# One packed start and a last gate computed by pairs of chunks, in a two-layer decoder trunk on eight cores

### Which function is being tuned?

```
for i in 0, 1:
    hn = rmsnorm(h, norm_mix[i])
    h += mixer_i(hn)          # 0: forgetting + stick-breaking attention, 1: windowed attention with sinks
    h += swiglu(rmsnorm(h, norm_ffn[i]))
    gate = sigmoid(rmsnorm(h, norm_ple[i]) @ ple_w_gate[i])     # 1024 x 1024
    h += gate * (p[i] @ ple_w_proj[i])                          # 256 x 1024
return rmsnorm(h, norm_final)
```

### Which lines change?

1. **One packed input at the start.** Gains, the first chunk's weights and x come as one tensor, `first`, in four transfers (`load_first`): the first has the gains, two slices of weights and two of x, each other one two and two. Rows are 6432 and 6208 bytes. `scale_first` scales two slices each time, between the residues. ScalarE no longer waits for a gains transfer there; the seven scales are loaded once more into `gains` behind chunk 3. The `spin` has 14 products. h is filled in four copies as x lands, and the first q and k wait for them. Chunk 4's load no longer waits for the V projection, whose weights left that slot.
2. **The embedding of layer 1 with tokens on rows.** `project_embedding(kt)` puts columns 0 to 511 into rows 0 to 63 and 512 to 1023 into rows 64 to 127; ScalarE copies the bank once; `turn_embedding` is gone.
3. **The gate by pairs.** `gate_pair(k)` computes two chunks side by side (their order in the stream is changed for it), each accumulating all slices in its own 64 rows. h is turned to tokens on rows with `ident`. The sigmoid reads PSUM with r as its scale. Everything to the end is `[128, 512]`: no turn, no spread of r; square sums come from ScalarE's accumulator. The final gain is an input of 256 KB with tokens on rows, loaded ahead of the last four chunks.

```
-            sp.dma_start(w_first[:, :, :], t["w_first"]).then_inc(w0_in, 16)
-            sp.dma_start(gains[:, :], t["gains"]).then_inc(gains_in, 16)
-            load_x(0) ... load_x(3)
+            def load_first(i):
+                cols = slice(N_GAINS + i * N_FIRST if i else 0, N_GAINS + (i + 1) * N_FIRST)
+                sp.dma_start(start_in[:, cols], t["first"][:, cols]).then_inc(x_in[i], 16)
+            for i in range(4):
+                load_first(i)
             load(1)
             load(2)
             load(3)
+            sp.dma_start(gains[:, :], t["first"][:, 0:N_GAINS]).then_inc(gains_in, 16)
...
             for n in range(10, N_ALL):
+                if n == N_ALL - 4:
+                    sp.wait_ge(pv1_ready, NKV)
+                    sp.dma_start(gain_end[:, :], t["gain_end"]).then_inc(gain_end_in, 16)
                 load(n)
...
+            for i in range(4):                                     # GpSimd, ahead of factor(0)
+                pool.wait_ge(x_in[i], 16)
+                ins = pool.tensor_copy(h[:, 2 * i:2 * i + 2, :], windows[:, i, :, SEQ - KEPT:SEQ])
+            ins.then_inc(kept_done, 1)
...
-            pool.tensor_copy(h[:, :, :], x_win[:, :, SEQ - KEPT:SEQ]).then_inc(kept_done, 1)
...
             for k in range(2):                                     # ScalarE
-                act.wait_ge(h_done, 5 * KT + 4 * k + 4)
-                act.activation(sq1[:, 4 * k:4 * k + 4, :], h[...], ACT.Square).then_inc(sq_done, 1)
+                cols = slice(CW * k, CW * (k + 1))
+                act.wait_ge(pair_ready, k + 1)
+                act.wait_ge(r_done, 6)
+                act.activation(ple1_t[:, cols], ps[:, PAIR_BANKS[k], 0:CW], ACT.Sigmoid, scale=r_col[:, 20:21]).then_inc(sig_done[1], 1)
+                act.wait_ge(end_done, k + 1)
+                act.activation(sq_end[:, cols], h_end[:, cols], ACT.Square, accum_out=ssum_end[:, k:k + 1]).then_inc(sq_done, 1)
...
             for i in range(4):                                     # VectorE
+                scale_first(i)
                 window_low(2 * i)
                 window_low(2 * i + 1)
...
-                for k in range(24):
+                for k in range(14):
                     pe.matmul(ps[:, 2, 0:P], ones[:, :], ones[:, :], start=True, stop=True)
...
                 own(K_OUT + c, N_OUT[1] + c, ...)
                 if c == 0:
-                    turn_embedding()
+                    pe.wait_ge(e_done[1], 1)
...
-            for c in range(KT // 2):
-                own(K_GATE + c, ...); square_sums(5); turn_own(...); spread_factor(5)
+            gate_pair(0)
+            square_sums(5)
+            pe.wait_ge(h_done, 5 * KT)
+            for m in range(KT // 2):
+                for side in range(2):
+                    ins = pe.matmul(ps[OWN * side:OWN * (side + 1), H_TURN_BANK, m * P:(m + 1) * P], h[:, 4 * side + m, OFF[1]:KEPT], ident[:, :],
+                                    start=True, stop=True, skip_group_check=True)
+            ins.then_inc(h_turned, 1)
+            gate_pair(1)
             square_sums(6)
-            spread_factor(6)
```

More of the change, by code:

```diff
@@ L128, in raw_before @@
 def raw_before(n):
-    for k in range(n - 1, -1, -1):
+    for k in range(n - 1, 0, -1):
         if raw_slot(k) == raw_slot(n):
@@ L190, in hybrid_trunk @@
     den = small[:, 96:104]
+    ssum_end = small[:, 104:106]
     h = at("h", [P, KT, KEPT], F32, 97)
@@ L1457, in square_sums @@
                                             skip_group_check=True)
-                else:
+                elif v < 6:
                     for kt in range(KT):
                         pe.wait_ge(sq_done, 3 + 2 * (v - 4) + kt // 4 + 1)
-                        ins = pe.matmul(ps[0:tile, bank, 0:1], sq1[:, kt, :], ones[:, 0:1], start=kt == 0, stop=kt == KT - 1)
+                        for r0 in range(0, tile, OWN):
+                            ins = pe.matmul(ps[r0:r0 + OWN, bank, 0:1], sq1[:, kt, :], ones[:, 0:1], start=kt == 0, stop=kt == KT - 1,
+                                            skip_group_check=True)
+                else:
+                    for k in range(2):
+                        pe.wait_ge(sq_done, 3 + 2 * (v - 4) + k + 1)
+                        for r0 in (0, OWN):
+                            ins = pe.matmul(ps[r0:r0 + OWN, bank, 0:1], two_eyes[:, :], ssum_end[:, k:k + 1], start=k == 0, stop=k == 1,
+                                            skip_group_check=True)
                 ins.then_inc(ssq_ready, 1)
@@ L1826, in younger_values1, with project_embedding @@
                 product_own(V1_BANKS[1], N_V1, lambda kt: kt * CW, CW, lambda kt: x3[:, kt, P:KEPT], range(KT)).then_inc(v1_ready, 1)
-            def project_embedding(half):
+            def project_embedding(kt):
                 weights(N_EMB[1])
                 pe.wait_ge(p_in[1], 16)
-                ins = product_own(EMB1_BANKS[half], N_EMB[1], lambda kt: kt * DM + half * 512, 512, lambda kt: ple_in[1][:, kt, :], range(2))
-                if half:
+                for side in range(2):
+                    c0 = kt * DM + side * 512
+                    ins = pe.matmul(ps[OWN * side:OWN * (side + 1), EMB1_BANK, :], ple_in[1][:, kt, :], w_raw[raw_slot(N_EMB[1])][:, c0:c0 + 512],
+                                    start=kt == 0, stop=kt == 1, skip_group_check=True)
+                if kt:
                     ins.then_inc(e_ready[1], 1)
@@ L1854, in _ @@
             older_values1()
-            def turn_embedding():
-                pe.wait_ge(wide_kept, 1)
-                for m in range(KT):
-                    ins = turn_wide(1, y_emb, m, m * OWN)
-                ins.then_inc(wide_turned, 1)
             def turn1(g):
@@ L1939, in _ @@
             for half in range(2):
-                pe.wait_ge(wide_kept, 2 + half)
+                pe.wait_ge(wide_kept, 1 + half)
                 for m in range(4 * half, 4 * half + 4):
@@ L2052 @@
               "sinks": np.ascontiguousarray(np.repeat(a["od_sinks"].reshape(NHEADS // 2, 2).T, OWN, axis=0))}
+    gains = np.ascontiguousarray(np.concatenate([g.reshape(KT, P) for g in norms]).T)
+    w_first = first_chunk(a).reshape(P, 4, 2 * FCW)
     maps = []
@@ L2055 @@
         m = dict(shared, **masks(core))
-        m["x"] = features_first(window(a["x"][0], core, SEQ))
+        x = features_first(window(a["x"][0], core, SEQ)).reshape(P, 4, 2 * SEQ)
+        m["first"] = np.concatenate([gains, np.concatenate([w_first, x], axis=2).reshape(P, 4 * N_FIRST)], axis=1)
         m["pos"] = np.tile(window(a["positions"][0], core, KEPT), (P, 1))
@@ L2063 @@
     r = run_bass_kernel_spmd(nc, [{f"in_{name}": m for name, m in one.items()} for one in maps], core_ids=list(range(NCORES)))
-    out = [r.results[core]["out_0"].transpose(2, 1, 0).reshape(OWN, DM) for core in range(NCORES)]
+    out = [r.results[core]["out_0"].reshape(2, OWN, 512).transpose(1, 0, 2).reshape(OWN, DM) for core in range(NCORES)]
     return np.concatenate(out).reshape(a["x"].shape)
```

138 lines of the change are left out of this document (60 added, 78 removed).

### What does the profiler show before the change?

The page is one execution under the profiler, slowest core; times in us unless marked ns, Lnnn a source line. Parts: engine busy times, 40 slices in busy tenths (PEclk is TensorE's granted clock), DMA queues, the critical chain, the costliest instruction groups (busy, mean ns, idle before and its releaser), DMA issues.

```text
span 499.4 us, 8973 instructions; the slowest of 8 cores (494.8 to 499.4 us)
## 1 busy us (share of the span) xinstructions
PE 483.4 (97%) x3678; PEld 418.7 (84%) x3678; DVE 265.6 (53%) x429; ACT 244.0 (49%) x435; POOL 102.2 (20%) x134
## 2 busy tenths in 40 slices
PE   5999999999999999999999999999999999999994
PEld 5887888888898899899999999999997667776363
DVE  1846834658645727789998886553311721111013
ACT  1956828635435547965765665342432452222032
POOL 1041001010000006235445533002651000111000
PEclk9899999999999999999999999999999999999997
DMA  8974460600510419997777757679996999999960
GB/s 200 336 220 161 131 208 1 238 15 1 198 55 2 167 45 301 322 383 267 286 254 249 250 187 253 243 256 318 338 347 245 293 332 335 339 339 337 345 223 22
DMA packets 18088, 112.94 MB, mean 226 GB/s; under 512 B 2416, under 2 KB 3440, under 8 KB 4992
## 3 DMA queue, kind: packets, MB, share of 16 engines
q1 hardware_dynamic: 18048, 112.37, 66.4%
HBM read 112.08 MB, written 0.28 MB: 225 GB/s over the span
## 4 chain that ended last, share of the span: by engine, by line
PE 87%; issue 3%; POOL 3%; DVE 2%; DMA 2%; ACT 2%; SPq 0%; POOLq 0%; DVEq 0%; ACTq 0%
PE ps L1602 21%; PE ps L1613 15%; PE ps L1603 9%; PE ps L1769 4%; PE ps L1514 3%; PE ps L1430 3%; PE ps L1429 3%; PE ps L1431 3%; PE ps L1440 3%; PE ps L1491 2%; PE ps L1441 2%; PE ps L1442 2%; PE ps L1590 2%; DMA x_win<-in_x 2%; PE ps L1549 2%
## 5 line engine op out<-in xcount | busy, mean ns | idle before, releaser
L991 DVE TENSOR_TENSOR w_lo<-w_raw,w_hi 128x1024 fp32r<-128x1024 f32 x96 | 131.5, 1408 | 23.4 <-ACT w_hi L677 23.4
L677 ACT ACTIVATE w_hi<-w_raw 128x1024 fp32r<-128x1024 f32 x96 | 96.0, 1050 | 23.4 <-PE ps L1603 17.1
L1602 PE MATMUL ps<-x_two,w_hi 128*128 128x384 f32 x352 | 101.1, 360 | 1.1 <-DVE x_two L999 0.7
L1603 PE MATMUL ps<-x_two,w_lo 128*128 128x192 f32 x352 | 88.1, 250 | 0.0
L1602 PEld LDWEIGHTS ps<-x_two,w_hi 128*128 128x128 f32 x352 | 66.1, 188 | 2.1 <-DVE x_two L999 1.2
L1603 PEld LDWEIGHTS ps<-x_two,w_lo 128*128 128x128 f32 x352 | 67.2, 191 | 0.0
L1613 PE MATMUL ps<-w_raw,x 128*64 128x256 f32 x432 | 51.9, 381 | 0.2 <-DVE x L1354 0.2
L1602 PE MATMUL ps<-hid_two,w_hi 128*128 128x384 f32 x176 | 50.1, 359 | 0.0
L1603 PE MATMUL ps<-hid_two,w_lo 128*128 128x192 f32 x176 | 44.1, 250 | 0.0
L1613 PEld LDWEIGHTS ps<-w_raw,x 128*64 128x64 f32 x432 | 29.7, 137 | 11.6 <-DVE x L1354 0.6
L910 ACT ACTIVATE y_nat<-ps 128x256 f32<-128x256 f32 x34 | 13.0, 382 | 49.0 <-PE ps L1613 49.0
(11 more groups left out here) (233 smaller groups left out, 898.9 us busy)
## 6 DMA issues: line engine op xcount, KB each, us to landing
w_raw<-in_w SPq DMA_DIRECT2D x101, 1024.0 KB, 10.0
x_win<-in_x SPq DMA_DIRECT2D x4, 512.0 KB, 11.9
f_keys<-forget_cumsum SPq DMA_DIRECT2D x8, 256.0 KB, 6.1
w_first<-in_w_first SPq DMA_DIRECT2D x1, 1056.0 KB, 6.8
out<-result SPq DMA_DIRECT2D x2, 128.0 KB, 1.8
sb_mask_f<-in_sb_mask SPq DMA_DIRECT2D x1, 192.0 KB, 18.4
fox_mask_f<-in_fox_mask SPq DMA_DIRECT2D x1, 192.0 KB, 18.1
ple_in<-in_p SPq DMA_DIRECT2D x1, 192.0 KB, 12.4
```

The lines of the kernel that those rows point to most:

```text
L677: act.activation(w_hi[split_slot(n)][:, HALF_CHUNK[e]], w_raw[raw_slot(n)][:, HALF_CHUNK[e]], ACT.Copy).then_inc(w_hi_done, 1)
L991: ins = dve.tensor_tensor(w_lo[split_slot(n)][:, cs], w_raw[raw_slot(n)][:, cs], w_hi[split_slot(n)][:, cs].bitcast(F32), ALU.subtract)
L1602: pe.matmul(outp, w_hi[split_slot(n)][:, c0:c0 + P], both.rearrange("q e n -> q (e n)"), start=first and a == 0, stop=False, skip_group_ch ...
L1603: ins = pe.matmul(outp[:, 0:KEPT], w_lo[split_slot(n)][:, c0:c0 + P], both[:, 0, :], start=False, stop=last and a == len(kts) - 1, skip_gr ...
```

### What were the times without the change?

| | |
|---|---|
| median of 3 runs | 500.17 us (498.63 to 500.67) |
| profiled execution, its own time | 501.33 us |
| its span, slowest core (core 1) | 499.4 us |
| TensorE busy with matmuls | 483.4 us, 97% |
| VectorE, ScalarE, GpSimd busy | 53%, 49%, 20% |
| DMA, share of 16 engines' span | 66.4%, 112.4 MB |

### What did the forecast say?

Bound by one chain of TensorE work behind the first K projection, so lost start time persists. Start 3.7, embedding 0.9 and tail 1.2 sum to 5.8 us, from the median 500.17 to 494.4 us; range 491.7 to 497.4.

### Did it help?

Change in run time: -1.2%.

| | before | changed |
|---|---|---|
| median | 499.4 us (4 runs, 498.09 to 500.67) | 493.86 us (4 runs, 493.56 to 494.13) |
| ratio, 95% interval | 1 | 0.9877 (0.9851 to 0.9902) |
| profiled execution, its own time | 501.33 us | 494.13 us |
| its slowest span | 499.4 us (core 1) | 491.9 us (core 7) |

What follows compares the result with a forecast made beforehand.

Steps and rivals of the forecast that it cites:

- The start: Kernel start up to the first K projection: packed input lets V end earlier, slowest span 3.7 us less, bounds 1.6 and 5.5.
- the rounds of 4.0, 3.3 and 3.3: V projection: VectorE's three rounds of residues, additions and scaling after the second packed transfer lands, 10.6 us together.
- the copies: Start: GpSimd's copies of h hold up VectorE during the x stage, 0.4 us taken, nothing to 1.1.
- core 0's later 3 us: Behind the start: core 0 loses 3 us later, unaffected by the change, making it the slowest at 495.7 us.
- The embedding: Middle of the kernel: the embedding's turn leaves TensorE's chain, 0.9 us gained.
- The tail: Last gate to the result: 1.8 us saved behind the sigmoid less 0.6 us more work, gain 1.2 us (0.2 to 2.0).
- The square sums: Tail, between gate pairs: 32 records, 1.2 us if array halves run side by side, 2.4 if not, taken 1.8.
- turning h: Tail, between gate pairs: 16 records of 128 columns, 1.2 to 1.8 us, taken 1.4.
- The steps behind it: Tail, last turn to the result's first multiply: 5.25 us now, 1.8 less, so 3.5 us.
- No earlier landing: Rival at the start: packing lands x no earlier, start gives 1.6 us, total 3.7, time 496.5 us; chance 0.17.
- The weight stream: Rival at the gate: chunk 99 lands late for the first pair, 2.5 us lost, time 497.7 us; chance 0.09.
- The low clock: Rival at the start: TensorE stays at 1.2 GHz for the whole V pass, time 505.8 us, slower; chance 0.04.

Runs made afterwards that it cites:

- the late copies: Changed kernel with GpSimd's four copies of h moved below the window mask; second packed landing to first K product 13.2 us (13.7 to 13.9 before), slowest span 491.1 us.
- the two edits: Changed kernel with ScalarE scaling the first weights and the window's square sums moved behind the V projection; median 492.89 us (492.72 to 493.20).
- the one with the added load: Changed kernel with a 1 MB load to unused memory ahead of the final gain and last four chunks; slowest span 495.5 us.
- the halves apart: Changed kernel with last square sums and gate pairs doing one half of the rows, then the other; slowest span 497.4 us.

### Why was the prediction right, and which terms were off?

**The start: 3.7 us forecast, 3.5 measured between the slowest cores.** The first packed transfer landed at 7.5 us on core 7 and at 7.8 at the latest, where 6.6 stood, and V began at 8.2 instead of 7.3. The dummies ended at 6.8 to 8.3 us, not near 6.1: the mean of the 48 old records, 0.147 us, was too low for the first 28, which hold the slow ones. The run with 24 dummies shows that a later first product costs nothing on the cores whose x1 comes late. x1 came at 11.5 on the worst core; forecast 10.9, inside 9.5 to 12.3. From x1 to K 13.8 us against 13.9: the rounds of 4.0, 3.3 and 3.3 were 4.2, 3.5 and 3.4 with the copies, and the copies cost 0.5 against 0.4. That VectorE decides is shown by the late copies, whose 0.5 us come back at K, and by the two edits, which take VectorE off V and gain 1.35 us from x1 to K.

The 3.5 us are made of three things: 1.4 from a shorter way between the landing of the first 1.6 MB and K (13.8 us against 15.2 at full clock), 1.4 from the clock that did not fall, and 0.7 from that landing itself (11.5 us on core 7, 12.2 on core 1 before).

The step that failed here is which core would be slowest. I took core 0's later 3 us as part of the kernel and made it the slowest at 495.7. In none of the later profiles did a core lose them (K to G stayed within 0.9 us of the median in all but the one with the added load), so they were that execution's. They are no wait: by the starts of L1602's products, core 0 falls behind core 1 evenly by 2.7 us between 207 and 350 us. TensorE is busy throughout there on both cores, at a granted clock of 1.00, so the loss lies in the products' own time. Core 0 and then core 1 before:

```profile
L1602 PE MATMUL ps<-x_two,w_hi 128*128 128x384 f32 x352 | 102.9, 365 | 1.1 <-DVE x_two L999 0.7 <-DVE w_lo L991 0.3
...
L1602 PE MATMUL ps<-x_two,w_hi 128*128 128x384 f32 x352 | 101.1, 360 | 1.1 <-DVE x_two L999 0.7 <-DVE w_lo L991 0.3
```

The other cores have 360 or 361 ns. Why core 0's took longer stays open. The two errors, x1 later and core 0 not slow, cancelled: that 3.5 came so near 3.7 is luck. The fall of the clock on cores 1 and 5 is gone, as forecast.

**The embedding: 0.9 forecast, 0.9 measured**, and shown by putting it back.

**The tail: 1.2 forecast (0.2 to 2.0), 3.0 measured**, outside the bounds. This is the term that was mis-sized. Work from G to the sigmoid was put at 10.6 us, 0.6 more than before; it is 8.97, 1.0 less. The square sums were taken at 1.8 and took 1.1 to 1.2, the lower bound; turning h at 1.4 (lower bound 1.2) and took 0.9. The remaining 0.4 is overlap, where I had added groups end to end: the rows have the first load of the sums at 480.01, 0.4 us before pair 0 ends (476.75 + 3.67). From that end to the start of pair 1 at 482.03 it is 1.6 us for sums and turn, where the prediction had 3.2, and that is the whole miss. The steps behind it came to 3.21 us instead of 3.45: the last sums begin 1.98 us after the sigmoid and the mean 0.33 after them, where 0.5 was taken. The row with 15 loads in 1.11 us was of loads to one half only; the halves apart show what each would have cost in a row, and the turns of before, 32 records in 0.93 us, were the nearer row.

**The sum.** 5.8 us were forecast and 7.5 measured between the spans of the profiled executions, as the tail was forecast 1.8 us too small. That the median of 493.86 lies only 0.5 us from 494.4 is luck: the prediction took the profiled execution of before to be 1.2 us above its median, and by the four runs it was 1.9; how far the slowest core's start falls behind differs from run to run in the kernel before. The chance of faster adds up to 0.87, not 0.89.

**The rivals.** *No earlier landing* came nearer to the truth than its 0.17 says, as to the landing; its time of 496.5 did not come, as it kept x1 at 12.3 and gave the copies the full 1.1 us. The landing of the first 1.6 MB is the first x transfer's with the old start (median of cores 10.4 and 10.3 us in two profiles, 12.2 and 11.7 at the latest) and x1 with the packed one (medians 10.0 to 10.8 and latest 10.9 to 11.7 in eleven profiles). That the packing brings these bytes sooner is not shown. What it does bring is that V starts with half of them: the shorter way to K and the clock that did not fall are 2.8 of the start's 3.5 us. *The weight stream* is not late in the profile of the changed kernel, but the margin is gone: in its second profile chunk 101 cost core 5 0.3 us, and the wait shows in single cores of other runs (up to 1.1 us before pair 1, on core 0 with 24 dummies). Its price, had it come, was set too low, since a wait of over 2 us was followed by a fall of the clock. *The low clock* did not come with 14 dummies. With 4 the slow records cost 0.5 us at the median, not the 14 of a whole pass.

The Trainium skill, "SBUF — State Buffer", section "SBUF: two separate sides", has one of VectorE and GpSimd hold the shared port pair for a whole instruction, and the other wait, where VectorE reads two inputs in SBUF. The late copies agree that there is a price; it was 0.5 us, less than that of three full copies. Those are 1.5 us and not 1.1, as a copy takes 0.51 us where it stands late, not the 0.37 that I worked out from the larger copy. GpSimd waited too: in the changed kernel its copies took 0.55 to 1.08 us each.

### What carries over to other kernels?

Where every core's time is its start plus a fixed chain, compare cores with each other before costing a change: the spread of the spans against one early mark tells what a microsecond there is worth. A core that loses time late in a single profile is not evidence of the kernel, and should widen a range, not set its middle; and where the slowest core's start differs from run to run, the gain between two profiles is not the gain between two medians. Cost small products to alternating halves of the rows by a row of the same pattern, and let neighbouring groups overlap by a load or so.

### What did the runs show of the hardware?

- With 4 dummy products the first V records take up to 0.81 us against 0.39, while the granted clock in those rows is 1.00. The same holds for the first dummies in every run (0.58 us and then 0.42 against 0.27). The granted clock alone doesn't tell a slow start.
- A wait of 2.3 us in front of a gate pair was followed by a fall of the granted clock to 1.2 GHz for 3.4 us, in which the pair took 1.7 us longer. In the kernel before, idle stretches of 2.03 us (core 5) and 3.28 us (core 1) ahead of V were followed by a fall, and one of 1.85 us (core 6) was not; with the changed kernel's 1.15 us on core 7 there was none either.
- 32 products of 64 rows take 1.8 times as long in runs of one half as in alternation (5.9 us against 3.3 from first to last start).
